# Which buffers gb's second piece and m1.4's first piece take at the turn between two layers

## The edit

gb's second piece (number 32) is no longer served from `leaving`, the list [7, 5, 6, 4] of places that empty at the turn, and comes under the general rule, the place with the oldest last piece. The list keeps its last entry, 4, and piece 33, m1.4's first, takes that.

```diff
+OF_RING = PIECE0["gb"] + 1
 ...
     for n in range(PIECES):
         if n in PLACED:
             b = PLACED[n]
-        elif n >= REFILL and leaving:
+        elif n >= REFILL and leaving and n != OF_RING:
             b = leaving.pop(0)
         else:
             spare = n < PIECE0["m1.0"] or REFILL <= n < PIECE0["wq1.1"]
             area = REFILL <= n < PIECE0["wq1.0"]
             b = min((x for x in last if x < RING or (area if x == AREA else spare)), key=last.get)
```

## The computation

```python
def conv_mixer(h, w_in, conv_w, w_out):
    gb, gc, hh = jnp.split(h @ w_in, 3, axis=-1)
    u = gc * hh
    ...                              # y: width-3 convolution of u along the tokens
    return (gb * y) @ w_out

def peer(h, wq, subkeys, U, V):
    ...
        q = (xb @ wq).reshape(PEER_BLOCK, PEER_HEADS, 2, PEER_DK)
        ...                          # top 16 of 16,384 experts per token and head: idx, gates g
        act = jax.nn.gelu(jnp.einsum("nhed,nd->nhe", U[idx], xb), approximate=False)
        return jnp.einsum("nhe,nhed->nd", g * act, V[idx])
```

## Baseline

| | |
|---|---|
| median of three | 637.17 us |
| the profiled execution | 629.67 us; span of its slowest core 627.6 us |
| spans of the eight cores | 619.5 to 627.6 us |
| busy share PE, DVE, ACT, POOL | 68%, 40%, 26%, 18% |
| DMA over the span | 200.43 MB, 319 GB/s |
| chain that ended last | DMA 45%, PE 32%, DVE 8%, issue 7%, ACT 6% |

### Its profile

The page is one execution under the profiler, slowest core; times in us unless marked ns, Lnnn a source line. Parts: engine busy times, 40 slices in busy tenths (PEclk is TensorE's granted clock), DMA queues, the critical chain, the costliest instruction groups (busy, mean ns, idle before and its releaser), DMA issues.

```text
span 627.6 us, 5119 instructions; the slowest of 8 cores (619.5 to 627.6 us)
## 1 busy us (share of the span) xinstructions
PE 427.4 (68%) x1766; PEld 140.1 (22%) x1766; DVE 253.4 (40%) x750; ACT 164.1 (26%) x436; POOL 110.8 (18%) x116
## 2 busy tenths in 40 slices
PE   0777999775584567476466838998848668565665
PEld 0425444432131112011001102332421202110001
DVE  1202341254742545363233212212556567664433
ACT  4102232142241322221222113001333342422223
POOL 0202000003222212222123000000032333433310
PEclk9987969998688857667555678999996858855555
DMA  8999999999999999999999977999989999999991
GB/s 237 333 329 332 335 330 334 333 340 327 332 332 335 330 337 316 323 337 328 339 334 337 315 274 231 326 334 333 337 321 320 340 341 335 339 325 331 339 343 78
DMA packets 22524, 200.43 MB, mean 319 GB/s; under 512 B 2650, under 2 KB 3130, under 8 KB 4194
## 3 DMA queue, kind: packets, MB, share of 16 engines
q0 software_dynamic: 14112, 102.77, 49.5%
q1 hardware_dynamic: 8258, 97.29, 46.0%
q10 hardware_dynamic: 128, 0.05, 0.0%
HBM read 199.78 MB, written 0.31 MB: 319 GB/s over the span
## 4 chain that ended last, share of the span: by engine, by line
DMA 45%; PE 32%; DVE 8%; issue 7%; ACT 6%; SPq 1%; POOL 1%; DVEq 0%; POOLq 0%; ACTq 0%
DMA GBUF<-peer_uv,IDX 33%; PE PS L454 12%; PE PS L733 6%; DMA GBUF<-peer_uv,NEAR_IDX 6%; DMA RINGB<-weights 6%; DVE GBUF L1193 3%; PE PS L545 2%; PE PS L487 2%; PE PS L651 2%; PE PS L430 2%; PE PS L681 1%; ACT AREA_D L907 1%; PE PS L593 1%; ACT GEL L906 1%; ACT AREA_A L871 1%
## 5 line engine op out<-in xcount | busy, mean ns | idle before, releaser
L733 PE MATMUL PS<-GBUF,AREA_D 128*64 128x512 f32 x392 | 158.3, 910 | 141.8 <-ACT AREA_D L907 141.8
L415 POOL DMA_INDIRECT GBUF<-peer_uv,IDX x96 | 99.8, 1040 | 434.9 <-PE PS L733 223.7
L1193 DVE CUSTOM_DVE_ANT_0 GBUF<-GBUF,AREA_A 128x1024 f32<-128x1024 f32 x64 | 78.2, 1224 | 90.2 <-DMA GBUF<-peer_uv,IDX 89.6
L905 ACT ACTIVATE GEL<-DOT 128x1 f32<-128x1 f32 x98 | 19.8, 202 | 250.0 <-DVE DOT L1193 250.0
L733 PEld LDWEIGHTS PS<-GBUF,AREA_D 128*64 128x64 f32 x392 | 27.1, 179 | 256.7 <-ACT AREA_D L907 242.5
L454 PE MATMUL PS<-RINGB,CONDX 128*64 128x512 f32 x208 | 60.9, 739 | 2.4 <-DMA RINGB<-weights 2.4
L1193 DVE CUSTOM_DVE_ANT_0 GBUF<-GBUF,AREA_B 128x1024 f32<-128x1024 f32 x16 | 19.6, 1225 | 49.3 <-DMA GBUF<-peer_uv,IDX 49.3
L907 ACT ACTIVATE AREA_D<-TAB,GEL 128x64 f32<-128x64 f32 x98 | 34.2, 349 | 3.2
L1193 DVE CUSTOM_DVE_ANT_0 GBUF<-GBUF,AREA_C 128x1024 f32<-128x1024 f32 x16 | 19.6, 1225 | 31.5 <-DMA GBUF<-peer_uv,IDX 31.4
L906 ACT ACTIVATE GEL<-GEL,GATE 128x1 f32<-128x1 f32 x96 | 28.4, 295 | 3.1
L454 PEld LDWEIGHTS PS<-RINGB,CONDX 128*64 128x64 f32 x208 | 17.8, 172 | 49.1 <-issue 45.8
(11 more groups left out here) (199 smaller groups left out, 416.7 us busy)
## 6 DMA issues: line engine op xcount, KB each, us to landing
RINGB<-weights SPq DMA_DIRECT2D x27, 2048.0 KB, 26.9
GBUF<-weights SPq DMA_DIRECT2D x14, 2048.0 KB, 25.1
AREA_A<-weights SPq DMA_DIRECT2D x3, 2048.0 KB, 16.9
AREA_A<-x_all SPq DMA_DIRECT2D x3, 512.0 KB, 7.4
GBUF<-peer_uv,IDX POOLq DMA_INDIRECT x96, 14.5
RINGB<-w_kv SPq DMA_DIRECT2D x1, 1024.0 KB, 37.4
TAB<-table SPq DMA_DIRECT2D x1, 1023.5 KB, 11.5
WPOOL<-w_pool SPq DMA_DIRECT2D x1, 256.0 KB, 35.6
```

Of the source, the lines that this page charges most:

```text
L415: pool.indirect_dma_start(out=GBUF[:, i % GATHERS, :], out_offset=None, in_=peer_uv, in_offset=bass.IndirectOffsetOnAxis(ap=rows, axis=0))\
L733: ins = T.matmul(half_rows(ACC_BANK, half), WM[:, i % GATHERS, :], GBUF[:, i % GATHERS, c0:c0 + HALF], start=at == 0, stop=i == mine[-1], ...
L905: own.do(A.activation(GEL[:, s:s + 1], DOT[:, s:s + 1], ACT.Gelu))
L1193: V.tensor_tensor_reduce(out=rows, in0=rows, in1=XB[g][:, 0, :], scale=1.0, scalar=0.0, op0=ALU.mult, op1=ALU.add, accum_out=DOT[:, i % GA ...
```

## On the chip

Run time went up by 3.6%.

The changed kernel took 657.20 us (median of five, 656.57 to 659.07), against 637.17 us before (by now also a median of five): a ratio of 1.0364, 95% interval 1.0294 to 1.0434, so it is slower. Its profiled execution took 656.57 us, with a span of 654.5 us on its slowest core (core 0), against 629.67 and 627.6 us before. It moved the same 200.43 MB, at 306 GB/s over the span instead of 319.

The account below looks back on a forecast made before the run. The prediction took DMA bytes to bound the kernel from the turn on: a transfer stall of some 25 us is paid in full at the end, 637 + 25 = 662 us, range 652 to 673 us.

Parts of the forecast that it names:

- That the rule of the diff leaves gb's second piece where it was, and makes m1.4's first piece wait for it: gb's second piece stays in the third gather buffer; m1.4's first piece waits there until TensorE finishes gb at 411.1 us.
- A hole of some 25 us in the transfers: Behind the waiting load the queue stands still from near 388 us to about 413 us, some 25 us without transfers.
- TensorE reaches the end of m1.3 19 us late or a few more, and the first gather moves by about as much: After the hole, m1.3 ends near 456 instead of 436.9 us; the first gather moves from 460.79 to about 480 us.
- So from the turn on the end is set by bytes, and an idle DMA microsecond there is paid at the end: From the turn on, with DMA engines 0.97 busy, bytes set the end, so each idle DMA microsecond there lengthens the kernel.
- the hole at the turn: Transfers at only 39 GB/s at 374 to 379 us, the queue waiting for the last gathered rows; forecast to stay.
- The sum: Behind 413 us, 75.5 MB at 332 GB/s take 227 us, to 640 instead of 616 us: 25 us later, 662 us.
- The way to no slowdown, gathers held by latency that would give back half of the stall: Second layer's gathers run closer together, giving back more than half the stall: near 648 us or below; within 2%: 0.05.

## Review

### Why the prediction was right, and where it was wrong

The main cause: m1.4's first piece goes into the buffer in which gb's second piece still lies, so its load waits until TensorE has used gb, and the in-order queue behind it stands still. For 26 us nothing moves (12 GB/s); TensorE then gets m1.4, c_out and m1.3 late, the first gather of the second layer goes out 95.4 us behind gc instead of 73.8, and the gathers behind it, which fill the DMA engines, can't make it up. With gb's second piece sent to a free ring buffer instead, so that no load waits for it, the kernel was back at 1.0002 of the time before; with the wait kept but put four pieces further back in the stream, and two of the later places as in the changed kernel, it took 1.0027.

**That the rule of the diff leaves gb's second piece where it was, and makes m1.4's first piece wait for it.** Right. The queue shows four loads into gather buffers where it had three, the fourth at 415 us, directly behind gb's last matmul at 407.91 + 7.09 = 415.0 us.

**A hole of some 25 us in the transfers.** Right: 26 us at 12 GB/s on the slowest core. Its length is TensorE's time to the end of gb, so it lasted 5 us longer on the two cores whose granted clock was 0.81 over gc, hh and gb (28.8 us against 23.8).

**TensorE reaches the end of m1.3 19 us late or a few more, and the first gather moves by about as much.** Right, and nearer the upper end: the first matmul with the queries' weights comes 73.2 us behind gc instead of 52.3, 20.9 later, and the first gather 21.6 later. The lower clock has a small part in it. On the slowest core the first 16 matmuls of m1.4, behind 8.30 us without work, took 6.22 us at a granted clock of 0.59, and the next 16, the same work, 3.65 at 1.00; the kernel before holds 1.00 through m1.4, c_out and m1.3. The Trainium skill, "TensorE: Matmul & The Clock Gate", section "What's actually happening", has the array fall to 1.2 GHz when idle and back to 2.4 GHz when busy; the trace agrees: the granted clock is 0.50, the lower level, at the end of that idle stretch (424 to 425 us), and 1.00 at 431.5 to 437.8 us. Most of that time doesn't reach the first gather, because TensorE then waits for later pieces anyway (2.01, 2.76 and 2.09 us). What reaches it are the last 16 matmuls of m1.3: 5.35 us on three cores, 3.65 on the other five.

**"So from the turn on the end is set by bytes, and an idle DMA microsecond there is paid at the end."** This step failed, though the sum built on it came out. The prediction read it from DMA engines that are 0.97 busy on both sides of the turn. But between the turn and the first gather the weights fill the time rather than set it: TensorE's chain through gc, m1.4, c_out and m1.3, and then the choice of experts, says when the gathers can start, and in the kernel before the stream happens to last about as long (350 GB/s at 437 to 461 us, up to the first gather). Two runs show it. With gb's second piece in the ring buffer, the hole at the turn was filled too, the stream was through earlier and the DMA engines stood half idle around the first gather (158 GB/s); the time was 1.0002. With 4.1 MB of the last pieces not loaded, worth 12 us by the sum of bytes, the changed kernel took 258.6 us from gc's first matmul to the end, against 260.7 and 264.4 in its two profiles with all bytes, and its ratio to the kernel before stayed at 1.0372; its transfers were at rest, 1 GB/s, just ahead of the first gather. The same 4.1 MB taken from pieces that TensorE was waiting for left 251.7 us, and 11.1 us less for the whole kernel. The Trainium skill, "Perfetto Trace Analysis", section "Optimization Strategy", says that the most contended engine can change over the stages of a kernel. The trace agrees: a DMA share of 0.97 looks alike in two stages of the kernel before, and the runs show that it doesn't set the time of the first. That bytes set the second, behind the first gather, is read from its share and from the waits for gathers in its chain; no run here cut the gathers' bytes.

**The sum.** 25 us were forecast and 24.3 measured from gc to the end, 21.6 ahead of the first gather through TensorE's chain and 3.0 behind it, where the last weights still share the transfers with the gathers: with the last 4.1 MB cut, first gather to end fell from 167.3 to 164.3 us (the two profiles of the changed kernel differ by 2.1 us there, so this part is less sure). The sum counted bytes behind the hole, 640 against 616 us, which is 24, and took the length of the hole, 25. That this agreed with the measured way, through TensorE's chain, was luck: the restarted stream and the chain were late by nearly the same amount. The measured medians differ by 20.0 us, 657.20 against 637.17, and the changed kernel's lies below the forecast 662 and inside its range of 652 to 673 us; the kernel before spread over 630.38 to 640.88 us, so its median is uncertain by some of that difference. On another chip the gap was 20.2 us, 646.15 against 625.99.

**The way to no slowdown, gathers held by latency that would give back half of the stall.** Nothing was given back: first gather to end went from 166.4 to 169.4 us, at 336 GB/s.

### What to carry to other kernels

When a load is given a buffer, look up which use it must wait for, and how much of an in-order queue stands behind it: here one load that had to wait for the use of the piece just ahead of it stopped transfers for 26 us, while the same wait put four pieces later, with 8.4 MB of loads ahead of it, cost nothing that could be told from zero (1.0027). A busy DMA share doesn't say that bytes set the end of that stage; ask what the next stage waits for, and test it by taking equal bytes from pieces that are waited for and from pieces that aren't (here 8.9 us against 2.1 from gc's first matmul to the end).

### What had not been expected of the hardware

Idle transfers can be free right beside a stage in which they are 0.97 busy: 6 us at 1 GB/s ahead of the first gather, with the last two pieces of the stream cut short, left no mark on when that gather went out (94.3 us behind gc, against 94.1 and 95.4 with the whole stream). A stall of the queue also leaves TensorE at a lower clock: in the changed kernel 16 matmuls took 6.22 us behind the wait, at a granted clock of 0.59, and 3.65 us directly after, at 1.00. Later waits for loads hid most of that here. Where two of the pieces behind the first were cut short, nothing hid it: m1.4's 32 matmuls took 9.18 us at 0.77, against 7.02 in the kernel before, and no load was waited for behind them.
